# Reordering VectorE's work, the PSUM banks and the output products around differential attention in a four-layer kernel

### What is the reference?

```python
def blk(qs):                      # 128 queries, 4 heads, d = 48, v of 96 columns
    a, b = qs
    s1 = jnp.einsum('bqhd,bkhd->bhqk', a, k1).astype(jnp.float32) * scale
    s2 = jnp.einsum('bqhd,bkhd->bhqk', b, k2).astype(jnp.float32) * scale
    w = jax.nn.softmax(s1, axis=-1) - lam * jax.nn.softmax(s2, axis=-1)
    return jnp.einsum('bhqk,bkhe->bqhe', w.astype(v.dtype), v)
...
b_out = _diff_merge(_diff_attend(rope(q[..., :d]), rope(q[..., d:]), k1, k2, vd, lam), subln_g, lam_init)
...
y = jnp.concatenate([a_out * jax.nn.silu(na_g), b_out * jax.nn.silu(df_g),
                     c_out * jax.nn.silu(cv_g)], axis=-1) @ w_out
x_new = x + gate * _rms(y, g_post)
```

### What was edited?

It reorders steps and changes banks; the arithmetic stays.

- Differential stage: `doT` and the first `yo` of a finished tile come one item later (at h == 1 of the next tile, `doT` ahead of `dT`, where they were at h == 0 with `doT` behind the first `yo`); the last `yo` of the tile before the last comes behind the loop. The transposes of the third value group (`dv`, l, 2) come behind `dS` of item 4 instead of ahead of it.
- Banks: `doT` uses bank 7 (bank 6 for the last tile) instead of 4; `yo` of the last tile uses banks 4 and 5 instead of 7 and 5.
- VectorE, from the third item on: the maxima of item n ahead of the combination of item n - 1, which was first.
- Neighbourhood stage of layer 1: one `gate` step moves from the third of the first units to ahead of them.
- GLA stage: `gate` steps 2, 3 and 4 come later, and one more `split` may come by `Aqk` 2, 1.

```diff
@@ schedule(), GLA stage
     add("va", "AA", 2)
-    add("a", "gate", "A", 2)
     add("aa", "Ao", 1)
     add("vvvv", "AdS", 2)
     add("va", "AA", 3)
-    add("a", "gate", "A", 3)
+    add("a", "gate", "A", 2)
     add("aa", "Ao", 2)
     add("vvvv", "AdS", 3)
-    add("a", "gate", "A", 4)
+    for i in (3, 4):
+        add("a", "gate", "A", i)
     add("aa", "Ao", 3)
@@ schedule(), beside(n)
             elif n == 3:
                 add(*values[2])
+            elif n == 4:
+                add("vv", "dv", l, 2)
@@ schedule(), splits
-            while split < min(n + units - (key[0] in ("Bproj", "BS") or key == ("Aqk", 2, 1) or key[0] == "hcT") + (key[0] == "nq") - (key[:2] == ("gate", "C1")), end):
+            while split < min(n + units - (key[0] in ("Bproj", "BS") or key[0] == "hcT") + (key[0] == "nq") - (key[:2] == ("gate", "C1")), end):
@@ neighbourhood()
-    filled(2 - l)
+    filled(2)
     for u in range(DEPTH):
         add("aa", "nS", l, *units[u])
         if u < 2:
             softmax(u)
-        if u < 2 or l:
             filled(1)
@@ diff_stage()
     def projected(u):
 
+        add("v", "doT", l, u)
         todo.extend((u, half, piece) for half in range(2) for piece in range(2))
@@
-            if h == 0 and i:
+            if h == 1 and i:
                 projected(tiles[i - 1])
             add("a", "dT", l, t, h)
-            if n == 4:
-                add("vv", "dv", l, 2)
@@
             if todo:
                 project()
-            if h == 0 and i:
-                add("v", "doT", l, tiles[i - 1])
             add("v" if h == DH - 1 else "", "dPV", l, t, h)
@@
     before, last = tiles[-2:]
+    project()
     for half in range(2):
         add("", "yo", l, last, half, 0)
@@ fixed_banks()
     if kind == "doT":
-        return (4,)
+        return (6,) if key[2] == TT - 1 else (7,)
     if kind == "yo":
-        return (5,) if key[2:4] == (TT - 1, 1) else (7,)
+        return (4 + key[3],) if key[2] == TT - 1 else (7,)
@@ VectorE, dS
-                    if (t, h) != diff_items(l)[0]:
+                    if (t, h) == diff_items(l)[1]:
                         diff_combine(n - 1)
                     for i in range(2):
                         full(dve, key, i)
                         chained(nc.vector.reduce_max(d_max[:, p, i:i + 1], halves(t, i), AX_XY if t < TT else AX_X))
                         scaled(d_neg[:, p, i:i + 1], d_max[:, p, i:i + 1], -diff_scale).then_inc(diff_negmax, 1)
+                    if n > diff_at(l, *diff_items(l)[1]):
+                        diff_combine(n - 1)
```

### Where does the old version spend its time?

One profiled execution on the slowest core, in us unless ns is written; L12 is line 12 of the kernel. 1 busy time (PEld: TensorE's weight loads), 2 busy tenths in 40 slices (PEclk: granted clock), 3 DMA queues, 4 the chain that ended last, 5 costly groups with the idle time before them and its releaser, 6 DMA issues.

```text
span 1681.2 us, 22715 instructions
## 1 busy us (share of the span) xinstructions
PE 1611.9 (96%) x8854; PEld 1267.5 (75%) x8854; DVE 980.2 (58%) x1787; ACT 642.2 (38%) x1224; POOL 142.6 (8%) x192
## 2 busy tenths in 40 slices
PE   6999999999999999999999999989998999999998
PEld 6976777887888888887887778865565887787654
DVE  1355364456466556565356877566675386776663
ACT  3365353424323324354222435234452225434441
POOL 4132010000000000011000100001111010000010
PEclk9999999999999999999999999999999999999999
DMA  8221233435655755453132111230003242213100
GB/s 287 76 68 58 101 138 94 113 81 139 167 155 133 168 161 154 140 127 115 42 127 79 53 51 38 101 131 9 0 26 95 86 146 57 57 38 126 51 13 38
DMA packets 171234, 161.33 MB, mean 96 GB/s; under 512 B 40359, under 2 KB 154265, under 8 KB 171097
## 3 DMA queue, kind: packets, MB, share of 16 engines
q1 hardware_dynamic: 151928, 126.97, 25.6%
q10 hardware_dynamic: 16928, 25.27, 4.6%
q0 software_dynamic: 2272, 7.64, 1.4%
HBM read 149.80 MB, written 11.18 MB: 96 GB/s over the span
## 4 chain that ended last, share of the span: by engine, by line
PE 77%; DVE 13%; ACT 4%; issue 3%; DMA 1%; POOL 1%; ACTq 0%; POOLq 0%; DVEq 0%
PE psum L2495 43%; PE psum L2466 12%; PE psum L2990 9%; PE psum L2527 6%; DVE arena L1920 3%; PE psum L2518 2%; PE psum L2653 2%; PE psum L2576 2%; DVE wring_r L1997 2%; PE psum L2557 1%; DVE arena L1892 1%; DMA arena<-in_ctx 1%; DVE psum L2327 1%; ACT arena L1796 1%; DVE stat L2324 1%
## 5 line engine op out<-in xcount | busy, mean ns | idle before, releaser
L2495 PE MATMUL psum<-hT_r,wring_r 128*128 128x512 f32 x1696 | 576.1, 394 | 13.6 <-ACT arena L1510 5.1
L2495 PEld LDWEIGHTS psum<-hT_r,wring_r 128*128 128x128 f32 x1696 | 320.4, 189 | 89.0 <-issue 19.2
L2495 PE MATMUL psum<-arena_r,wring_r 128*128 128x256 f32 (+1 forms) x1360 | 359.7, 334 | 0.8 <-ACT branch L1510 0.8
L1510 ACT ACTIVATE arena<-psum 128x512 f32<-128x512 f32 (+6 forms) x256 | 149.3, 611 | 423.7 <-PE psum L2495 240.9
L2495 PEld LDWEIGHTS psum<-arena_r,wring_r 128*128 128x128 f32 x1360 | 218.7, 190 | 26.3 <-issue 2.0
L2466 PE MATMUL psum<-arena 128*128 128x96 f32 (+9 forms) x1460 | 214.0, 359 | 12.6 <-ACT arena L1833 4.4
L2495 PE MATMUL psum<-arena_r 128*128 128x512 f32 (+1 forms) x720 | 224.2, 349 | 0.0
L2466 PEld LDWEIGHTS psum<-arena 128*128 128x128 f32 (+5 forms) x1460 | 155.7, 186 | 62.5 <-issue 36.3
L2495 PE MATMUL psum<-hT_r,arena_r 128*128 128x512 f32 x448 | 177.6, 397 | 0.9 <-ACT arena L1510 0.9
L2527 PE MATMUL psum<-ident,arena 128*128 128x128 f32 (+3 forms) x1056 | 138.0, 277 | 21.7 <-DMA arena<-in_g_post 10.1
L2527 PEld LDWEIGHTS psum<-ident,arena 128*128 128x128 f32 (+3 forms) x1056 | 118.1, 142 | 46.2 <-issue 16.6
(11 more groups left out here) (217 smaller groups left out, 1873.7 us busy)
## 6 DMA issues: line engine op xcount, KB each, us to landing
wring<-in_w_in_b SPq DMA_DIRECT2D x54, 512.0 KB, 5.9
arena<-in_w_mod ACTq DMA_DIRECT2D x16, 1536.0 KB, 8.4
wring<-in_w_in SPq DMA_DIRECT2D x16, 1536.0 KB, 6.8
wring<-in_w_out SPq DMA_DIRECT2D x8, 2048.0 KB, 8.6
wring<-in_w_in_a SPq DMA_DIRECT2D x5, 1536.0 KB, 6.5
arena<-x_dram SPq DMA_DIRECT2D x3, 2048.0 KB, 13.5
wring<-in_w_in SPq DMA_DIRECT2D x6, 1024.0 KB, 5.5
arena<-ebias_dram SPq DMA_DIRECT2D x144, 32.0 KB, 1.9
```

Of the source, the lines that this page charges most:

```text
L1510: return nc.scalar.activation(out, in_, ACT.Copy, scale=scale)
L2495: ins_ = nc.tensor.matmul(b[0:hi.shape[2], 0:width], w[:, k], v[:, k], start=k + p == 0, stop=(k, p) == (KT - 1, 2))
```

### What were the times without the change?

| | |
|---|---|
| time, median of 3 runs | 1687.14 us (1683.29 to 1687.89) |
| profiled execution's own time | 1683.29 us |
| its span | 1681.2 us |
| TensorE matmul busy | 1611.9 us (96%) |
| VectorE busy | 980.2 us (58%) |
| ScalarE busy | 642.2 us (38%) |
| GpSimd busy | 142.6 us (8%) |
| mean granted TensorE clock | 0.993 |
| chain that ended last | PE 77%, DVE 13%, ACT 4%, issue 3% |

### What was expected?

The prediction took TensorE to bound the kernel, 1611.9 us busy out of 1681.2. Its terms, -5.0 - 0.4 - 2.0 - 1.0 + 2.4 = -6.0 us, gave 1681.1 us from 1687.14, range 1674.5 to 1687.5.

### What happened to the run time?

New time over old: 1.0134, so slower.

The change makes the kernel slower: 1709.62 us, median of 4 runs (1706.38 to 1710.97), against 1687.52 us for the kernel before. The ratio is 1.0134, with a 95% interval of 1.0112 to 1.0155, or 22.6 us.

The account below looks back on a forecast made before the run.

Parts of the forecast that it names:

- The maxima taken first: Start of differential attention, layer 1: about 1 us goes of a 1.73 us score-product wait for exponentials behind the combination.
- The way to the other side: Item without filler and late combinations add 1 us per item over 16 layer 1 items: 1693 us; slower chance 0.08.
- A lowered clock: Tail of layer 0: 16 instructions after the 3.53 us wait take 8.63 us, against 7.11 later; 1.5 us more.
- the unlikely case: Waits of 1 us per item over 16 layer 1 items, clock lowered again: 1693 us; slower chance 0.08.
- Output products one item later: Differential attention, both layers: output products start one item later, leaving one more item per layer unfilled; 2.4 us back.
- the item without filler: One more item per layer has no filler; such an item waits 1.21 us, 2.4 us back for two layers.
- The GLA part: Reordered gates of the GLA part and the extra early weight split: zero, give or take 2 us.
- The tail: End of differential attention: banks 4 and 5 and one product placed ahead gain 5.0 us; layer 1 loses 0.40 us there.
- The values' transposes moved behind the scores: Start of the stage in layer 1: they wait 0.99 us for bank 5; moved, they find it free.

### Why was the prediction wrong?

It forecast 6.0 us faster, and the kernel became 22.6 us slower. The main cause is the new order of VectorE's work in differential attention. VectorE takes the maxima of item n ahead of combining item n - 1. The maxima need the scores of item n, but the combination doesn't; before the change it ran while TensorE computed those scores. Now VectorE stands idle until the scores are there (1.81 us), spends 2.2 us on the maxima, and TensorE, with no other work in these items, waits 2.16 us for the combination before it can transpose. Behind such waits its clock was lowered, and that cost more than the waits. This edit alone, on the kernel before, took 1704.0 us against 1685.3, a ratio of 1.0104 (1.0083 to 1.0125); the changed kernel without it took 1696.9 us in place of 1709.6.

Point by point:

- *The maxima taken first take about 1 us off a wait for the exponentials.* This step failed, and it is the one that decided. The waits for the exponentials (1.24, 1.73 and 1.21 us) did go, but waits for the combination came in their place. The step looked at one item, where the combination stood ahead of maxima that were ready, and took VectorE's order as free to swap. In three of the first items the combination had filled time in which VectorE had nothing else: it ended 0.20 to 0.43 us before the scores came. There the swap saved nothing and put both maxima (2.2 us) ahead of what TensorE needs next. The Trainium skill, PSUM — Partial Sum Buffer, section Engine vs sequencer instructions, states that the queues of ScalarE, VectorE and GpSimdE are strict FIFO; the trace agrees, as the combination stood behind maxima whose scores were not there, idle for 1.81 us, and did not pass them.
- *The way to the other side was a wait of 1 us per item over 16 items, with the clock lowered once more, 1693 us.* The mechanism was named, its place and size were not right. By its own numbers, 16 us on top of the forecast 1681.1, it would have been 1697 us or more. In the steady part of layer 1, where each item has an output product of 3.6 us as filler, TensorE still takes 7.09 us per item as before and no such wait shows. The cost sits in the first items, which have no product: 2.16 us a time.
- *A lowered clock counts in the tail of layer 0 and in the unlikely case only.* This was put far too low. In the first eight items of layer 1 the mean granted clock was 1.00 before and 0.83 after. The two levels are 2.4 and 1.2 GHz; behind a wait of 2.16 us eight score instructions took 2.81 us and later 1.56 us. By estimate the lowered clock cost 11 us there, twice the added idle time of 5.6 us. With the maxima first as the only edit, idle time there grew by 1.0 us and busy time by 9.0. In the profiles of the four kernels with the combination first the mean clock of these items was 1.00, 0.97, 0.97 and 0.94, and they took 57 to 59 us; in the four with the maxima first it was 0.83, 0.85, 0.90 and 0.80, and they took 67 to 71 us. The Trainium skill, TensorE: Matmul & The Clock Gate, section What's actually happening, says that a clock gate is set by how busy the engine has been recently; the trace agrees, as the clock fell in the stretch where TensorE's idle time had grown from 5.9 to 11.4 us.
- *Output products one item later give back 2.4 us.* Right in sign and mis-sized: put back in the changed kernel, they save 8.4 us. Besides the item without filler, the transpose of each finished tile now waits for ScalarE to empty bank 7 of the product before, 3.9 us in six waits. That was overlooked, since the old place used bank 4.
- *The GLA part is worth nothing, give or take 2 us.* Wrong: with the combination put back ahead of the maxima the kernel took 1696.9 us, and with the GLA part put back as well 1689.0, 7.8 us less by the ratios. One more weight split stands ahead of copies on VectorE that TensorE waits for, 2.28 us, and the granted clock was 0.50 for 3 us behind that wait; with the GLA part put back both are gone. How much of the 7.8 us is gates and how much is split stays open.
- *The tail gains 5.0 us in layer 0 and 0.4 us in layer 1.* Right in mechanism, and more in size: the banks alone on the kernel before gave 7.9 us (5.7 to 10.1). The 3.53 us and the 0.40 us waits are gone. From the last item's scores to the last 16 instructions of the output products of layer 0 it is 27.10 us (1247.47 to 1274.57) where it was 32.35 (1246.92 to 1279.27), 5.25 us less. The rest isn't located in a row: the two profiles differ by only 3.9 us (spans 1681.2 and 1677.3), as the kernel before was profiled in its fastest run. In the whole change a part of this gain was lost again, as the value product ahead of the last output products of layer 0 waits 1.70 us. One detail was read wrongly: VectorE only reads bank 7 at 1267.94, and ScalarE frees it after that, from 1268.72.
- *The values' transposes moved behind the scores save a wait of 0.99 us.* That wait went, but TensorE then waits 3.80 us for the copies of those values, which stand behind the maxima and the combination. With the combination put back it still waits 2.41 us for them. With the move undone the changed kernel was no faster (1713.3 us), so the move doesn't explain the loss; that it gains 1 us isn't shown, and by the 2.41 us it may well cost.

By the ratios, inside the change: order on VectorE 12.5 us, GLA part 7.8 us, and 2.4 us for the rest. These three add up to the measured 22.6 us by the way they were formed, as differences along one row of kernels, so the sum is no check of its own. The rest holds the later output products, the banks, the moved values and the moved gate of the neighbourhood stage; that the cost of the first is nearly met by the gain of the banks is argued from their single runs, and the neighbourhood gate wasn't timed alone.

### What carries over to other kernels?

On an engine that runs in order, ask of each of two operations to be swapped what it waits for and who waits for it: work whose input is ready belongs ahead of work whose input another engine is still making. Look at all stages of the loop, above all the ones without filler work, and not only at the item that shows the wait. A bundle of reorderings should be timed in parts: here the one part shown to give a gain, the banks of the last tile worth 7.9 us, was buried under three that cost 12.5, 7.8 and 8.4 us, each timed with some other part of the change in or out, so that they don't simply add up.

### What did the runs show of the hardware that was not expected?

A lowered clock after short waits cost as much as the waits or more: over the whole changed kernel TensorE's busy time grew by 12.7 us and its idle time by 12.6 us, though no wait in the first eight items of layer 1 was over 3.80 us. Whether a wait lowers the clock isn't fixed by its length alone. The kernel before and the kernel with the maxima first have the same program in their first 1000 us, and both wait some 3.2 us there for the same operation. The wait and the granted clock from 280 to 290 us, first of the kernel before:

```profile
280.88 0.47 PE L2495 MATMUL psum<-hT_r,wring_r 128*128 128x512 f32 x1 [3.20 <-DVE arena_r L2024]
```

```profile
280.00:290.00 10.00, 9.12 (x40) 7.61 (x41) 9.56 (x13) 6.48 (x9) 0.00 (x0) 1.00 0.50 110
```

And of the kernel with the maxima first:

```profile
282.67 0.77 PE L2497 MATMUL psum<-hT_r,wring_r 128*128 128x512 f32 x1 [3.19 <-DVE arena_r L2024]
```

```profile
280.00:290.00 10.00, 7.33 (x20) 5.82 (x21) 9.92 (x13) 6.71 (x10) 0.00 (x0) 0.66 0.71 173
```

The mean clock was 1.00 in one and 0.66 in the other, and the first product took 0.47 and 0.77 us. By 1077 us, still ahead of the first changed step, the same transposes start 4.4 us later in the second profile (1081.17 against 1076.79).

A second case is the start of differential attention in layer 1, in the kernel before and in the one that differs only in the banks of the last tile. Both have the same two waits of 0.99 and 1.73 us there. The granted clock of the same 19 us, first of the kernel before, then with the new banks:

```profile
1561.00:1580.00 19.00, 15.07 (x96) 10.55 (x95) 13.71 (x28) 7.50 (x14) 1.21 (x2) 1.00 0.31 112
```

```profile
1556.00:1575.00 19.00, 16.28 (x91) 11.72 (x90) 12.35 (x24) 6.29 (x11) 1.21 (x2) 0.82 0.31 112
```

A part of the differences of a few us between single profiles of these kernels is of this kind, so the sizes above go by the ratios of repeated runs.
